# Two-layer hybrid encoder: norm, turn and store of block 0 moved into the gathers of block 1, and the last pair of experts taken row by row

## The edit

Four things. On ScalarE, the square and the root of block 0 (`squares(3)`) are done behind the weights of pair 70; VectorE does its part (`root(3)`) behind the dots of pair 74, and scales block 0 there. In the first layer TensorE turns the scaled block behind pair 80 and ScalarE applies the next layer's gain behind pair 84; in the last layer the block is stored at once, and the final gain is loaded at pair 70. What is left for both ends of a layer is block 1. The last pair of each layer goes through dots, weights and matmuls row by row, with a semaphore for each row. And behind the last weights ScalarE takes a root of a constant, which loads the table of the root.

```diff
+def pair_steps(m):
+    return [(m + 1, range(PAIR))] if m < LAST else [(LAST + 1 + s, range(s, s + 1)) for s in range(PAIR)]
...
+            sync.wait_ge(early_out, 1)
+            sync.dma_start(out[0, 0:P, :], h2[:, 0, :]).then_inc(stored, 16)
             sync.wait_ge(out_ready, 1)
-            sync.dma_start(out[0].rearrange("(b p) d -> p b d", p=P), h2[:]).then_inc(stored, 16)
-            sync.wait_ge(stored, 16)
+            sync.dma_start(out[0, P:SEQ, :], h2[:, 1, :]).then_inc(stored, 16)
+            sync.wait_ge(stored, 32)
...
                 def turn_normed():
 
                     wait(xn_ready, 1, L)
+                    if L > 0:
+                        pe.wait_ge(early_empty.sem, early_empty.at(L - 1, 2))
                     for j in range(4):
                         for k in (2 * j, 2 * j + 1):
-                            for b in range(TB):
+                            for b in range(0 if L == 0 else 1, TB):
...
-                        pe.wait_ge(diag_ready.sem, diag_ready.at(L, m + 1))
-                        for s in range(PAIR):
-                            for n in range(2):
...
-                        ins.then_inc(pair_used.sem, 1)
+                        for n_step, slots in pair_steps(m):
+                            pe.wait_ge(diag_ready.sem, diag_ready.at(L, n_step))
+                            for s in slots:
+                                for n in range(2):
...
+                            ins.then_inc(pair_used.sem, 1)
...
+                        if m == BLOCK_PAIRS + 16 and L + 1 < DEPTH:
+                            wait(early_normed, 1, L)
+                            wait(bank_empty, FILLS, L)
+                            for j in range(2):
+                                for t in range(4):
+                                    ins = pe.transpose(bank[j][:, t * P:(t + 1) * P], h2[:, 0, (4 * j + t) * P:(4 * j + t + 1) * P],
+                                                       ident)
+                                ins.then_inc(early_full.sem, 1)
...
             def gained(m0, gain, L):
                 param = param_of(L)
+                cols = slice(0 if L == 0 else P, SEQ)
...
-                squares(0, L, 0, TB)
+                squares(0, L, 0 if L == 0 else 1, TB)
...
                         weigh(p, i)
+                        if m == BLOCK_PAIRS + 6:
+                            if L + 1 == DEPTH:
+                                act.dma_start(g2row[:], final_row.broadcast_to([P, DM])).then_inc(peer_loaded.sem, 16)
+                            act.wait_ge(x_ready.sem, x_ready.at(L, TB))
+                            squares(3, L, 0, 1)
+                        if m == BLOCK_PAIRS + 20 and L + 1 < DEPTH:
+                            next_param = param_of(L + 1)
+                            for k in range(KD):
+                                if k % 4 == 0:
+                                    wait(early_full, k // 4 + 1, L)
+                                ins = act.activation(hT[:, k, 0:P], bank[k // 4][:, k % 4 * P:(k % 4 + 1) * P], ACT.Copy,
+                                                     scale=next_param("n1g", k, 1))
+                                if k % 4 == 3:
+                                    ins.then_inc(early_empty.sem, 1)
+                        if m == LAST:
+                            act.activation(warm[:], const("ones")[:, 0:1], ACT.Sqrt)
...
             act.wait_ge(x_ready.sem, x_ready.at(DEPTH, 1))
-            act.dma_start(g2row[:], final_row.broadcast_to([P, DM])).then_inc(peer_loaded.sem, 16)
-            squares(0, DEPTH, 0, TB)
+            squares(0, DEPTH, 1, TB)
...
                     for s in range(PAIR):
+                        if m == LAST:
+                            wait(tail_row[s], 16, L)
                         row = ring[q][:, s, 0:DM]
...
-                    ins.then_inc(dots_done.sem, 1)
+                        if m == LAST or s == PAIR - 1:
+                            ins.then_inc(dots_done.sem, 1)
...
+                        if m == BLOCK_PAIRS + 10:
+                            root(3, 0, 1)
+                            if L + 1 < DEPTH:
+                                dve.tensor_scalar(h2[:, 0, :], x_tok[:, 0, :], rstd[:, 0:1], None, ALU.mult)\
+                                    .then_inc(early_normed.sem, 1)
+                            else:
+                                dve.wait_ge(peer_loaded.sem, peer_loaded.at(DEPTH, 16))
+                                dve.scalar_tensor_tensor(out=h2[:, 0, :], in0=x_tok[:, 0, :], scalar=rstd[:, 0:1],
+                                                         in1=g2row[:], op0=ALU.mult, op1=ALU.mult).then_inc(early_out, 1)
...
-                                .then_inc(gathered[q], 16)
+                                .then_inc(gathered[q] if m < LAST else tail_row[s].sem, 16)
```

More of the change, by code:

```diff
@@ L90 @@
 LAYER_PAIRS = TB * BLOCK_PAIRS
+LAYER_STEPS = LAYER_PAIRS + PAIR - 1
+LAST = LAYER_PAIRS - 1
+def pair_steps(m):
+    return [(m + 1, range(PAIR))] if m < LAST else [(LAST + 1 + s, range(s, s + 1)) for s in range(PAIR)]
 LOG_TERMS = [1.0 / (2 * k + 1) for k in range(8, 0, -1)]
@@ L164, in encoder_kernel @@
         lamp = fixed("lamp", [P, 2, HD])
+        warm = fixed("warm", [P, 1])
         ossq = fixed("ossq", [P, TB * HEADS])
@@ L277, in encoder_kernel @@
         alog_exp = sem("alog_exp", 1)
-        sq_done = sem("sq_done", 3)
-        ms_ready = sem("ms_ready", 3)
-        rms_ready = sem("rms_ready", 3)
+        sq_done = sem("sq_done", 4)
+        ms_ready = sem("ms_ready", 4)
+        rms_ready = sem("rms_ready", 4)
         xn_ready = sem("xn_ready", 3)
@@ L337, in encoder_kernel @@
         gathered = [once(f"gathered{q}") for q in range(RING_PAIRS)]
[L338 to L342, removed]
+        tail_row = [sem(f"tail_row{s}", 16) for s in range(PAIR)]
+        early_full = sem("early_full", 2)
+        early_empty = sem("early_empty", 2)
+        early_normed = sem("early_normed", 1)
+        early_out = once("early_out")
+        dots_done = sem("dots_done", LAYER_STEPS)
+        gelu_done = sem("gelu_done", LAYER_STEPS)
+        wgt_ready = sem("wgt_ready", LAYER_STEPS)
+        diag_ready = sem("diag_ready", LAYER_STEPS)
+        pair_used = sem("pair_used", LAYER_STEPS)
         acc_begun = sem("acc_begun", TB)
@@ L701, in _ @@
                         m = BLOCK_PAIRS * b + k
-                        pe.wait_ge(diag_ready.sem, diag_ready.at(L, m + 1))
-                        for s in range(PAIR):
-                            for n in range(2):
-                                ins = pe.matmul(bank[b0 + n][:], diag[:, PAIR * (m % 2) + s, :],
-                                                ring[m % RING_PAIRS][:, s, DM + n * 512:DM + (n + 1) * 512],
-                                                start=False, stop=True, skip_group_check=True)
-                        ins.then_inc(pair_used.sem, 1)
+                        for n_step, slots in pair_steps(m):
+                            pe.wait_ge(diag_ready.sem, diag_ready.at(L, n_step))
+                            for s in slots:
+                                for n in range(2):
+                                    ins = pe.matmul(bank[b0 + n][:], diag[:, PAIR * (m % 2) + s, :],
+                                                    ring[m % RING_PAIRS][:, s, DM + n * 512:DM + (n + 1) * 512],
+                                                    start=False, stop=True, skip_group_check=True)
+                            ins.then_inc(pair_used.sem, 1)
                         for t0, qb, tiles, _, scored, _ in LATE:
@@ L735, in gained @@
                     for k in (2 * j, 2 * j + 1):
-                        ins = act.activation(hT[:, k, :], two(j)[:, k % 2, :], ACT.Copy, scale=param(gain, k, 1))
+                        ins = act.activation(hT[:, k, cols], two(j)[:, k % 2, cols], ACT.Copy, scale=param(gain, k, 1))
                     ins.then_inc(bank_empty.sem, 1)
@@ L931, in weigh @@
                     m = BLOCK_PAIRS * b + j // PAIR
[L932 to L936, removed]
-                    gates = gate_w[:, b].rearrange("p h k -> p (h k)")
@@ L938, in weigh @@
[L938 to L947, removed]
@@ L948, in weigh @@
-                    ins.then_inc(diag_ready.sem, 1)
+                    gates = gate_w[:, b].rearrange("p h k -> p (h k)")
+                    for n_step, slots in pair_steps(m):
+                        act.wait_ge(dots_done.sem, dots_done.at(L, n_step))
+                        c0, c1 = j + slots[0], j + slots[-1] + 1
+                        act.activation(gel[:, b, c0:c1], act_u[:, b, c0:c1], ACT.Gelu).then_inc(gelu_done.sem, 1)
+                        if i == 0:
+                            act.wait_ge(gate_ready.sem, gate_ready.at(L, p + 1))
+                        act.wait_ge(gelu_done.sem, gelu_done.at(L, n_step))
+                        for s in slots:
```

(37 more changed lines are left out.)

## The computation

```python
def rmsnorm(x, g):
    xf = x.astype(jnp.float32)
    y = xf * lax.rsqrt(jnp.mean(xf * xf, axis=-1, keepdims=True) + RMS_EPS)
    return y.astype(x.dtype) * g

def peer_ffn(h, wq, keys, u_tab, v_tab):
    ...
    def expert_block(args):
        hx, ix, gx = args
        u = jnp.take(u_tab, ix, axis=0)
        act = jax.nn.gelu(jnp.einsum('btkd,btd->btk', u, hx).astype(jnp.float32), approximate=False)
        wgt = (act * gx).astype(hx.dtype)
        return jnp.einsum('btk,btkd->btd', wgt, jnp.take(v_tab, ix, axis=0))
...
    for l in range(DEPTH):
        h = rmsnorm(x, norm1_g[l])
        proj = h @ w_in[l]
        ...
        x = x + (g_att * a_out + g_ssm * m_out) @ w_out[l]
        x = x + peer_ffn(rmsnorm(x, norm2_g[l]), peer_wq[l], peer_keys[l], peer_u[l], peer_v[l])
    return rmsnorm(x, final_g)
```

## Where the time went without the edit

| what | value |
|---|---|
| measured, median of three executions | 2347.09 us (2343.81 to 2347.88) |
| the profiled execution's own time, and its span | 2345.26 us, 2343.0 us |
| DMA in the slices that hold nothing but the expert stage | 421 to 423 GB/s, all 16 engines busy |
| one dot on VectorE (L1456) | 1.22 us, two to a pair |
| gelu (L933), one diagonal (L946) on ScalarE | 0.20 us, 0.39 us |
| issue of one gather on GpSimd (L1577) | 0.94 to 1.0 us |
| layer boundary: two squares (L725), 16 transposes (L412), 8 gains (L736) | 1.06 + 1.04 us, 3.68 us, 3.40 us |
| end: two squares (L725), two scalings (L1505) | 1.06 + 1.04 us, 2.48 us |

### Its profile

The page is one execution under the profiler, slowest core; times in us unless marked ns, Lnnn a source line. Parts: engine busy times, 40 slices in busy tenths (PEclk is TensorE's granted clock), DMA queues, the critical chain, the costliest instruction groups (busy, mean ns, idle before and its releaser), DMA issues.

```text
span 2343.0 us, 23088 instructions
## 1 busy us (share of the span) xinstructions
PE 2054.4 (88%) x8224; PEld 1313.9 (56%) x8224; DVE 1347.4 (58%) x3274; ACT 755.0 (32%) x2027; POOL 570.7 (24%) x598
## 2 busy tenths in 40 slices
PE   7999999999988877777699999999998888777775
PEld 6688888865444432222286888888654444322222
DVE  2377269247766676664414772781576765766644
ACT  2143257013333233323311432660233333233232
POOL 1000002013433433333210000020244343333331
PEclk9999999999999999999999999999999999999999
DMA  5423444759999999999833334446699999999996
GB/s 193 148 109 144 171 163 172 278 215 358 421 421 422 421 421 423 421 421 422 351 131 110 144 117 164 176 159 277 251 381 421 421 422 421 421 421 421 422 421 263
DMA packets 91425, 706.28 MB, mean 301 GB/s; under 512 B 10768, under 2 KB 10896, under 8 KB 16816
## 3 DMA queue, kind: packets, MB, share of 16 engines
q0 software_dynamic: 79424, 554.87, 57.8%
q1 hardware_dynamic: 11168, 146.29, 16.2%
q10 hardware_dynamic: 720, 3.67, 0.4%
HBM read 702.56 MB, written 1.18 MB: 300 GB/s over the span
## 4 chain that ended last, share of the span: by engine, by line
PE 56%; DMA 29%; DVE 7%; ACT 4%; issue 2%; POOL 2%; DVEq 0%; POOLq 0%; SPq 0%; ACTq 0%
PE bank L438 23%; PE bank L705 13%; DMA w_ring<-in_peer_uv,ex_i 9%; PE bank L423 7%; DMA ring_c<-in_peer_uv,ex_i 7%; DMA ring_d<-in_peer_uv,ex_i 6%; DMA ring_f<-in_peer_uv,ex_i 6%; PE bank L648 3%; PE bank L459 2%; PE bank L595 2%; PE bank L614 2%; DVE w_ring L1456 1%; ACT diag L946 1%; DVE ring_c L1456 1%; DVE ring_f L1456 1%
## 5 line engine op out<-in xcount | busy, mean ns | idle before, releaser
L438 PE MATMUL bank<-hT,w_ring 128*128 128x256 f32 x2560 | 570.4, 383 | 1.9 <-ACT hT L736 1.9
L438 PEld LDWEIGHTS bank<-hT,w_ring 128*128 128x128 f32 x2560 | 485.5, 191 | 74.7 <-issue 7.4
L933 ACT ACTIVATE gel<-act_u 128x2 f32<-128x2 f32 x256 | 51.9, 203 | 796.3 <-DVE ring_d L1456 166.0
L705 PE MATMUL bank<-w_ring,diag 128*128 128x512 f32 x416 | 196.2, 615 | 47.8 <-ACT diag L946 47.8
L705 PE MATMUL bank<-ring_c,diag 128*128 128x512 f32 x400 | 190.5, 621 | 47.5 <-ACT diag L946 47.5
L705 PE MATMUL bank<-ring_a,diag 128*128 128x512 f32 x416 | 191.1, 602 | 46.4 <-ACT diag L946 46.4
L705 PE MATMUL bank<-ring_d,diag 128*128 128x512 f32 x416 | 191.0, 602 | 43.9 <-ACT diag L946 43.7
L705 PE MATMUL bank<-ring_f,diag 128*128 128x512 f32 x400 | 185.6, 607 | 48.6 <-ACT diag L946 48.6
L1577 POOL DMA_INDIRECT ring_a<-in_peer_uv,ex_i x104 | 101.3, 974 | 340.5 <-DVE ex_i L1399 182.4
L946 ACT ACTIVATE diag<-cst,wgt 128x128 f32<-128x128 f32 x512 | 177.5, 394 | 18.7 <-PE bank L705 10.7
L1456 DVE SCALAR_TENSOR_TENSOR ring_d<-ring_d,h 128x1024 f32<-128x1024 f32 x104 | 123.3, 1223 | 89.2 <-DMA ring_d<-in_peer_uv,ex_i 89.0
(11 more groups left out here) (253 smaller groups left out, 2713.9 us busy)
## 6 DMA issues: line engine op xcount, KB each, us to landing
w_ring<-in_w_stream SPq DMA_DIRECT2D x60, 2048.0 KB, 8.4
fbuf<-cs_rows_dram POOLq DMA_DIRECT2D x32, 512.0 KB, 4.9
wq<-in_w_stream SPq DMA_DIRECT2D x6, 2048.0 KB, 12.9
out<-in_w_stream SPq DMA_DIRECT2D x2, 2048.0 KB, 15.6
keys<-in_keys_t ACTq DMA_DIRECT2D x2, 1024.0 KB, 4.9
ring_a<-in_peer_uv,ex_i POOLq DMA_INDIRECT x104, 13.9
w_ring<-in_peer_uv,ex_i POOLq DMA_INDIRECT x104, 13.9
ring_d<-in_peer_uv,ex_i POOLq DMA_INDIRECT x104, 13.8
```

The source lines that it names most:

```text
L438: ins = pe.matmul(two(m % 2)[:, j % 2, :], w[:, k, j * P:(j + 1) * P], hT[:, k, :], start=(k == 0), stop=(k == KD - 1))
L705: ins = pe.matmul(bank[b0 + n][:], diag[:, PAIR * (m % 2) + s, :], ring[m % RING_PAIRS][:, s, DM + n * 512:DM + (n + 1) * 512], start=Fals ...
L933: act.activation(gel[:, b, j:j + PAIR], act_u[:, b, j:j + PAIR], ACT.Gelu).then_inc(gelu_done.sem, 1)
```

## Expected

The prediction took the gathers to set the pace in the expert stage. Its sum was 2347.1 + 15 (holes) + 1.2 (gain) - 3.5 (boundary) - 6.3 (end) = 2353.5 us, range 2347 to 2358.5.

## Timing with the edit

Slower: a run takes 0.51% more time than it did.

With the change the kernel takes 2357.91 us (median of five, 2355.43 to 2362.05); beside it the kernel before took 2347.09 us. The ratio is 1.0051 (95% interval 1.0038 to 1.0065): about 12 us slower by the ratio and 10.8 by the two medians, where 6.4 were forecast. The ratio puts the time at 2359, just above the forecast's range, which ends at 2358.5; the median lies just inside it.

The account below looks back on a forecast made before the run.

Parts of the forecast that it names:

- ScalarE waits for four pairs: Expert stage: ScalarE's root behind pair 70 waits for VectorE behind pair 74; pair 71 is weighed only at about 2062.7.
- The ring's reserve: Expert stage gathers: a refill of a slot has about 8 to 9 us to spare.
- The size of the hole: Around pair 76 in each layer: the queue runs dry for 7 to 8 us, +15 in all.
- the prediction's own row: Gathers: on an idle queue a row lands some 6.5 us after its issue; the sum for pair 76 took 6.
- The boundary: Between layers: a square, a table load, and norm, transposes and gains of one block instead of two: -3.5 us, with the 1.2.
- GpSimd's memset: Layer boundary: 3.51 us from the copy's end, seems to hold VectorE's next wide operation.
- The end: Kernel's end: 1.2, square 1.04, table load 1.28, gain's issue 0.4, one scaling 1.2, half a store 1.2 go: -6.3 us.
- the gain's load: Last layer's gathers: the final gain's 0.5 MB, now loaded among them, adds 1.2 us.
- One cost: Last layer's gathers: block 0's store falls into the hole, so no time was added for it.

Follow-up runs that it names:

- the four experiments: The change with square and root behind pair 74 (2340.12 us), VectorE's part behind pair 72 (2340.31), or TensorE kept busy, ending early (2353.96) or to the end (2353.41).

## Review

### Why the prediction was right in its mechanism and short in its size

A pair is two gathered slots, and five pairs of buffers form the ring: pair 76 lands in the buffers that pair 71 leaves. A hole is a stretch in which no gather is under way because no buffer was free in time.

**Main cause: ScalarE waits for four pairs.** The change makes block 0's square and root on ScalarE behind pair 70, while the mean square between them is made on VectorE behind pair 74. Each engine works through its program in order, so ScalarE stood 16.2 us in layer 0 and 17.45 in layer 1, pair 71 got no weights, TensorE did not free its buffer, and the gather for pair 76 was issued so late that pair 76 came 16.97 and 15.48 us behind pair 75 instead of 4.97: 22.5 us lost. With the square and root put behind pair 74, and all else of the change left, the holes were gone and the kernel took 2340.12 us, ratio 0.9966 to the kernel before, against 2357.91 us and 1.0051 with the change. The prediction named this wait as what makes the kernel slower, and that was right.

**The ring's reserve: right.** The prediction took a refill to have 8 to 9 us to spare. With VectorE's part put behind pair 72, ScalarE stood 6.2 us in layer 0 and 7.5 in layer 1 and the loss was only 1.1 and 0.6 us; the kernel took 2340.31 us. The issue of pair 76's gather shows the reserve. Before, it came 7.88 us behind pair 71's dots. In layer 0 it came 8.5 us later than that with VectorE's part behind pair 72, 19.4 us later with the change, and 16.5 us later with the change and TensorE kept busy; the losses were 1.1, 12.0 and 8.5 us. In both layers of these three runs 7.4 to 9.4 us of the delay were free, and the rest was paid in full. Little of it comes back, since DMA runs at 421 GB/s all through the stage: in layer 0 the shift against the kernel before was 12.5 us at pair 76, 12.3 at pair 90 and 11.3 at the last pair's landing.

**The size of the hole: wrong, and this is the step that failed.** The prediction summed 7 to 8 us in each layer, with 3.7 us for the matmuls of the first pair after the wait, the length of a pair behind a gap of 1.2 us. That pair took 6.57 and 5.73 us: behind TensorE's standstill of 16 and 19 us the granted clock was at 0.50, and it stayed there for the first 5.8 and 3.3 us of that pair's matmuls, to 906 and 2076 us; from 907 and 2077 us on it was at 1.00. With TensorE kept busy by matmuls of constants until pair 71's weights were there (as diagonal matrices), the pair took 3.70 us, and the loss was 8.5 and 8.4 us. So of the 22.5 us 16.9 are the wait itself, for 15 forecast, and the other 5.6 went with the idle TensorE: by the trace 4.9 of it in pair 71's own matmuls at the lower clock, and 0.7 in a landing that was that much quicker when TensorE was kept busy, which nothing here ties to the clock. The 1.9 us by which the wait itself was undersized lie for the most part at the landing: on an idle queue it took 6.6 to 6.8 us from the end of the second issue with TensorE kept busy, and 7.4 and 6.7 with the change, where the sum had 6, less than the 6.5 us in the prediction's own row.

**The boundary: 2.6 us for 3.5, for the same reason.** The prediction gave 3.5 us off between the first layer's last gather and the first result of the next projection. The pieces came off as planned. The prediction also took GpSimd's memset to hold up VectorE's next wide operation, and that was there too: VectorE's scaling of block 1 took 2.21 us (the row at 1180.17) and ended 0.55 us behind the memset (1181.83). The same line took 0.75 us for each block in layer 0, where it ran at 9.83, behind the end of that layer's memset (9.33). In the four experiments the scaling took 2.20 or 2.21 us and ended 0.54 or 0.55 us behind the memset. In the kernel before, the operation held up was a narrow one, the mean square's step for the two blocks:

```profile
1170.78 1.27 DVE L1032 TENSOR_SCALAR rms<-ssq 128x2 f32<-128x2 f32 x1 [1.35 <-ACT xn L725]
```

It ended 0.02 us behind the memset (1172.03). At the kernel's end, with no memset beside it, the same step for two blocks took 0.17 us (L1499). Not every operation beside a memset is held up: in the kernel after, the six that VectorE made between the memset's start and the scaling took 0.14 to 0.29 us each. No run took the memset away, so the hold-up is read from these times alone, and no run shows what causes it.

But the projection behind it lost 1.9 us: with half the transposes it started 2.95 us behind TensorE's standstill instead of 4.61, and so it began at clock 0.50 (1185 to 1188 us) and 0.78 (1188 to 1191), where before the clock was at 0.50 from 1176 to 1177 but at 1.00 from 1178 on, and the projection began at 1178.60. With TensorE kept busy there, at clock 1.00 (1176 to 1187), it took 7.21 us to its first result again instead of 9.15.

**The end and the gain's load: right.** The end took 6.6 us less (6.3 forecast): the last pair row by row, a root's table loaded under the matmuls (1.28 us at 2344.39), one square, one scaling, half a store. The load of the final gain among the gathers cost 1.3 us in one pair (1.2 forecast). With the forecast's own sizes these terms and the boundary's give -8.6 us without the hole, and the kernel without the hole was 8.0 us faster than before by the ratio (interval 5.2 to 10.8) and 4.9 by the medians. One cost stood at nothing because the hole would hide it: without the hole a pair came 1.0 us late behind block 0's store. The gains were not tested one by one; their sizes are read from the traces.

**What stays open, and luck.** By the two traces the change cost 12.9 us. The stretches named here give 14.6, and the other 1.7 are what is left of shifts both ways in the rest of the executions. The largest are 3.0 us less between the boundary and the second layer's first pair, and 2.8 more over two of its first six pairs; the runs differ in these places, and none was made to explain them. That they brought the measured time nearer to the forecast was luck.

### What to carry to other kernels

When a chain that goes from one in-order engine to another and back is put into a pipeline, place its parts at the same step of the pipeline on both engines, or cut the wait so that it stays within the ring's reserve. Price a wait by that reserve: here DMA was the limit, at 421 GB/s, 7.4 to 9.4 us of a delay were free, and what exceeded them was paid in full. And price the first work behind a standstill of TensorE at the lower clock too, not only at the length read from the busy stream: here a pair that takes 3.70 us in the stream took 6.57 and 5.73 behind 16 and 19 us, with the clock at 0.50 as it began.

### What the runs showed of the hardware that was not expected

Shorter work behind a standstill of TensorE handed the low clock on to the next stage: with 8 instead of 16 transposes the projection began at clock 0.50, where it had begun at 1.00, and lost 1.9 us. And the clock fell also after a standstill was over: when the added matmuls ended 3.16 us early, the clock read 1.00 through those 3 us and 0.68 in the 3 us after the work had begun again; when they ended 0.59 us early it stayed at 1.00.

The standstill need not be long. The kernel before has eight pairs in its expert stages whose matmuls took 5.39 or 5.40 us, each behind 2.0 to 2.2 us in which TensorE stood; one of them is the row below, with the clock at 0.59 from 800 to 803 us. Three other pairs took 3.70 us behind an idle time as long (2.18 us at 878.21, with the clock at 1.00), so the idle time alone does not tell which it will be.

```profile
797.81 5.40 PE L705 MATMUL bank<-ring_c,diag 128*128 128x512 f32 x8 [1.99 <-ACT diag L946]
```
